# Fused transformer kernel: VectorE differences, rope sums and scalings as three-operand operations

**Profile.** One profiled execution on the slowest core, in us unless ns is written; L12 is line 12 of the kernel. 1 busy time (PEld: TensorE's weight loads), 2 busy tenths in 40 slices (PEclk: granted clock), 3 DMA queues, 4 the chain that ended last, 5 costly groups with the idle time before them and its releaser, 6 DMA issues.

```text
span 3015.0 us, 33747 instructions
## 1 busy us (share of the span) xinstructions
PE 2808.5 (93%) x13049; PEld 2263.9 (75%) x13049; DVE 1425.8 (47%) x2724; ACT 1120.0 (37%) x2095; POOL 994.5 (33%) x669
## 2 busy tenths in 40 slices
PE   5999998899999999999989998678899999999998
PEld 4788887678888788887877645446687888888887
DVE  5543445645546446364445467979524212212223
ACT  5111113444443444434434458854524212112124
POOL 2322223543434334344222353231213323223231
PEclk8999999999999999999989998789999999999999
DMA  5332332322222222122221110000111111111212
GB/s 205 91 98 70 94 91 86 100 73 67 58 58 71 58 57 65 50 70 58 58 77 42 71 58 14 8 1 1 63 42 42 42 56 49 42 53 40 62 35 78
DMA packets 302778, 185.22 MB, mean 61 GB/s; under 512 B 11743, under 2 KB 296987, under 8 KB 301339
## 3 DMA queue, kind: packets, MB, share of 16 engines
q1 hardware_dynamic: 301466, 178.88, 20.3%
q10 hardware_dynamic: 1152, 4.19, 0.4%
HBM read 169.77 MB, written 13.28 MB: 61 GB/s over the span
## 4 chain that ended last, share of the span: by engine, by line
PE 79%; DVE 9%; POOL 4%; ACT 3%; issue 3%; DMA 1%; SPq 1%; POOLq 0%; DVEq 0%; ACTq 0%
PE psum L1396 67%; PE psum L1512 3%; PE psum L1461 2%; DVE top_t L1979 2%; DVE work_t L1981 2%; PE psum L1490 1%; POOL w_lo_t L2469 1%; PE psum L1634 1%; PE psum L1529 1%; PE psum L1604 1%; POOL work_t L2518 1%; PE psum L1614 1%; SPq L2568 1%; POOL keep_t L2518 1%; DVE w_prob_t L2072 1%
## 5 line engine op out<-in xcount | busy, mean ns | idle before, releaser
L1396 PE MATMUL psum<-h_hi_t,w_hi_t 128*128 128x512 f32 x2576 | 1053.8, 409 | 48.5 <-POOL w_lo_t L2469 15.8
L1396 PE MATMUL psum<-h_hi_t,w_lo_t 128*128 128x512 f32 x2576 | 1018.5, 395 | 0.0
L1396 PE MATMUL psum<-h_lo_t,w_hi_t 128*128 128x512 f32 x2576 | 1017.9, 395 | 0.0
L2469 POOL TENSOR_TENSOR w_lo_t<-w_raw_t,w_hi_t 128x1024 fp32r<-128x1024 f32 (+4 forms) x223 | 486.3, 2181 | 1540.8 <-ACT w_hi_t L2134 1540.8
L1396 PEld LDWEIGHTS psum<-h_hi_t,w_hi_t 128*128 128x128 f32 x2576 | 493.2, 191 | 164.7 <-issue 32.4
L1396 PEld LDWEIGHTS psum<-h_hi_t,w_lo_t 128*128 128x128 f32 x2576 | 491.9, 191 | 107.7
L1396 PEld LDWEIGHTS psum<-h_lo_t,w_hi_t 128*128 128x128 f32 x2576 | 493.2, 191 | 98.6 <-issue 1.9
L2134 ACT ACTIVATE w_hi_t<-w_raw_t 128x1024 fp32r<-128x1024 f32 (+4 forms) x223 | 211.6, 949 | 389.4 <-PE psum L1396 211.2
L1778 DVE SCALAR_TENSOR_TENSOR x_t<-psum,mod_t,x_t 128x512 f32<-128x512 f32 x128 | 95.8, 750 | 296.7 <-PE psum L1396 296.7
L2259 ACT ACTIVATE prob_t<-prob_t,stat_t 128x256 f32<-128x256 f32 (+2 forms) x192 | 88.2, 460 | 239.6 <-DVE stat_t L1860 239.6
L1825 DVE TENSOR_TENSOR rot_t<-psum,cos_t 128x512 f32<-128x512 f32 x96 | 66.1, 689 | 185.5 <-PE psum L1396 183.6
(11 more groups left out here) (262 smaller groups left out, 3902.0 us busy)
## 6 DMA issues: line engine op xcount, KB each, us to landing
w_raw_t<-in_dil_w_in SPq DMA_DIRECT2D x64, 512.0 KB, 4.3
w_raw_t<-in_ada_w SPq DMA_DIRECT2D x48, 512.0 KB, 5.6
w_raw_t<-in_f_w_in SPq DMA_DIRECT2D x44, 512.0 KB, 3.9
w_raw_t<-in_conv_w_in SPq DMA_DIRECT2D x32, 512.0 KB, 4.3
w_raw_t<-in_w_mod SPq DMA_DIRECT2D x32, 512.0 KB, 5.6
w_first_t<-in_w_mod SPq DMA_DIRECT2D x8, 1024.0 KB, 14.1
x_park<-x_t SPq DMA_DIRECT2D x2, 4096.0 KB, 12.7
x_t<-x_park SPq DMA_DIRECT2D x16, 512.0 KB, 6.1
```

Of the source, the lines that this page charges most:

```text
L1396: done = e.matmul(bank_of(room), wp[:, s, k, :], ap[:, k, half_of(h)], start=(k == 0 and i == 0), stop=(k == kt - 1 and i == 2))
L2469: e.tensor_tensor(w_lo[:, s, 0:kt, :], w_raw[:, n % RAW, 0:kt, :], w_hi[:, s, 0:kt, :].bitcast(F32), ALU.subtract).then_inc(*up("w_lo", n))
```

**Timings so far.**

| | before |
|---|---|
| median of 3 runs | 3011.54 us |
| the profiled execution's own time | 3016.82 us |
| its span in the profile | 3015.0 us |
| TensorE matmul busy | 2808.5 us (93%) |
| VectorE busy | 1425.8 us (47%) |
| ScalarE busy | 1120.0 us (37%) |
| GpSimd busy | 994.5 us (33%) |
| share of the chain that ended last: TensorE / VectorE / GpSimd / ScalarE | 79% / 9% / 4% / 3% |
| mean granted TensorE clock | 0.966 |

**Reference program.**

```python
def apply_rope(x, cos, sin):
    ...
    x1, x2 = jnp.split(x.astype(jnp.float32), 2, axis=-1)
    return jnp.concatenate([x1 * cos - x2 * sin, x2 * cos + x1 * sin], axis=-1).astype(x.dtype)

def dilated_mixer(h, w_in, w_out, cos, sin):
    ...
    q = apply_rope(q.reshape(B, S, G, H, Dh), cos, sin)
    k = apply_rope(k.reshape(B, S, G, H, Dh), cos, sin)
    ...
    wts = jax.nn.softmax(jnp.stack(lses, axis=0), axis=0)
    o = jnp.sum(wts[..., None] * jnp.stack(outs, axis=0), axis=0)
    y = o.reshape(B, S, E).astype(h.dtype) * jax.nn.silu(z)
    return y @ w_out
```

**Change tried.** Of the two-operand operations of VectorE, five calls are written as `scalar_tensor_tensor`, which computes (in0 op0 scalar) op1 in1. The four that add, subtract or multiply two tensors take the constant 1.0 as their scalar. The row scaling, a `tensor_scalar` with a per-partition scalar before, keeps that scalar and takes a column of ones, broadcast along the row, as its second tensor. Order, waits, tiles and signals stay.

```diff
@@ -1828,13 +1828,15 @@
                     r, per = STRIDES[gi % G_RATES], HALF // STRIDES[gi % G_RATES]
                     sines, cosines = swp[:, b % 2, :], rot[:, b % 2, :]
                     q.wait_ge(*at("rope_swap", gi, j, h))
-                    e.tensor_tensor(sines, sines, sin[:, half_of(h)], ALU.mult).then_inc(*up("rope_sin", gi, j, h))
+                    e.scalar_tensor_tensor(out=sines, in0=sines, scalar=1.0, in1=sin[:, half_of(h)], op0=ALU.mult, op1=ALU.mult).then_inc(
+                        *up("rope_sin", gi, j, h))
                     to = qk[:, gi % 2, j, :].rearrange("p (c i) -> p i c", c=r)[:, h * per:(h + 1) * per, :]
                     if gi > 1:
                         q.wait_ge(*at("scores", *last_bundle(gi - 2)))
                     q.wait_ge(*at("rope_sin", gi, j, h))
-                    e.tensor_tensor(to, cosines.rearrange("p (i c) -> p i c", c=r), sines.rearrange("p (i c) -> p i c", c=r),
-                                    ALU.add).then_inc(*up("qk", gi, j, h))
+                    e.scalar_tensor_tensor(out=to, in0=cosines.rearrange("p (i c) -> p i c", c=r), scalar=1.0,
+                                           in1=sines.rearrange("p (i c) -> p i c", c=r), op0=ALU.mult, op1=ALU.add).then_inc(
+                        *up("qk", gi, j, h))
                 elif kind == "scores":
                     hd, j, room = a
                     g, tiles, width = tiles_of(j)
@@ -1897,7 +1899,8 @@
                     for u, t in enumerate(tiles):
                         _, n, off, _ = tile_plan(g, t)
                         row = prob[:, j, u * width + off:u * width + off + n]
-                        e.tensor_scalar(row, row, share[:, g, t:t + 1], None, ALU.mult).then_inc(*up("p", hd, j))
+                        e.scalar_tensor_tensor(out=row, in0=row, scalar=share[:, g, t:t + 1], in1=ones[:, 0:1].to_broadcast([P, n]),
+                                               op0=ALU.mult, op1=ALU.mult).then_inc(*up("p", hd, j))
                 elif kind == "gate":
                     hd, room = a
                     q.wait_ge(*at("o", hd, BUNDLES - 1))
@@ -1909,8 +1912,8 @@
                     k, h = a
                     if k % 2:
                         q.wait_ge(*at("d_hi", k, h))
-                        e.tensor_tensor(h_lo[:, k, half_of(h)], x[:, k, half_of(h)], h_hi[:, k, half_of(h)].bitcast(F32),
-                                        ALU.subtract).then_inc(*up("d_lo_v", k, h))
+                        e.scalar_tensor_tensor(out=h_lo[:, k, half_of(h)], in0=x[:, k, half_of(h)], scalar=1.0, in1=h_hi[:, k, half_of(h)].bitcast(F32),
+                                               op0=ALU.mult, op1=ALU.subtract).then_inc(*up("d_lo_v", k, h))
                 elif kind == "first_norm":
                     h, k, room = a
                     q.wait_ge(*at("spread", "dil", 0, h))
@@ -2086,8 +2089,9 @@
                     k, h = a
                     if k % 2 == 0:
                         q.wait_ge(*at("a_hi", k, h))
-                        e.tensor_tensor(h_lo[:, k, half_of(h)], q_all[:, k, half_of(h)], h_hi[:, k, half_of(h)].bitcast(F32),
-                                        ALU.subtract).then_inc(*up("a_lo_v", k, h))
+                        e.scalar_tensor_tensor(out=h_lo[:, k, half_of(h)], in0=q_all[:, k, half_of(h)], scalar=1.0,
+                                               in1=h_hi[:, k, half_of(h)].bitcast(F32),
+                                               op0=ALU.mult, op1=ALU.subtract).then_inc(*up("a_lo_v", k, h))
                 elif kind == "enter_ffn":
                     q.wait_ge(*at("product", out_items["lat"], 1))
                     q.wait_ge(*at("h_lo_v", "lat", 1, KD - 2))
```

**Effect.** The kernel needs nearly the same time, 0.23% more.

The kernel after the change took 3019.61 us (median of 16 runs, 3016.07 to 3024.27), the kernel before beside it 3012.49 us (16 runs, 3007.59 to 3017.13). The ratio is 1.0023 with a 95% interval of 1.0016 to 1.0029: slower by 7.1 us, a small loss, but clear of the spread.

What follows compares the result with a forecast made beforehand. The prediction took TensorE to bound the dilated layer, busy 194 to 197 us of each 200 us. Four calls cost nothing and the scaling's late turns add 1.5 us: 3011.5 + 1.5 = 3013 us, range 3006 to 3023 us.

Steps and rivals of the forecast that it cites:

- no measurable change as the likeliest case: Whole kernel: time within 0.2% of before, chance 0.75; faster by over 0.2% had 0.05, slower by over 0.2% had 0.20.
- That rope sums and differences cost nothing: VectorE's four two-tensor calls: three-operand form with constant scalar keeps their durations, 693 ns against 692 for 128x512.
- That the scaling grows by about 23 us of VectorE time: Row scaling in the dilated layer: 192 scalings take about 23 us more VectorE time, spread over 870 us.
- The estimates of 490 ns for 256 columns and 355 ns for 128: Row scaling on VectorE: three-operand durations estimated from 755 ns for 512 columns and 1285 for 1024, against about 345 and 274.
- two elements a cycle falling to one: Row scaling on VectorE: about two elements a cycle as a one-tensor operation, one with a second tensor.
- That 1.5 us of it reaches TensorE: TensorE's wait for scaled rows in the dilated layer: a few more late turns add 1.5 us.
- VectorE's idle half: Dilated layer: VectorE idles roughly 50 us in each 100, so about 3 us more per head should hardly reach TensorE.
- The rival that the scalings hold GpSimd back, to 3034 us: Scaling bursts delay TensorE and GpSimd's weight splits: half of 23 us shows, as much again lost; slower by over 0.2%: 0.20.

**Why the prediction was nearly right, and which term was too small.**

The forecast was 3013 us, no measurable change as the likeliest case, with 3006 to 3023 us as the range. The kernel took 3019.61 us: inside the range, but slower by 0.23% (0.16 to 0.29%), which had been given a chance of 0.20. Turns that come late for TensorE had been named, but at 1.5 us; that the range held is owed to its width.

**The main cause.** The row scaling, written with a second tensor, takes longer (median 477 ns for 345), and in one bundle of each head, the ninth of ten, this brings it behind the moment at which TensorE needs it. With this bundle's 32 scalings alone on three operands, and the other 160 as before, the kernel lost 6.9 us, as much as the whole change; with all but this bundle and the second one on three operands it lost nothing (3011.89 us against 3012.78). With the whole change kept but this bundle scaled earlier in VectorE's order, it took 3013.06 us against 3010.99, no longer a clear difference.

**That rope sums and differences cost nothing: right.** The kernel's own three-operand instructions with a constant scalar had shown 693 ns for 128x512 where the two-operand ones had 692. After the change the sine product has a median of 693 ns, and with these four calls alone changed the kernel took 3011.52 us against 3012.78. The sine product's mean had risen from 744 to 785 ns, but not by its form: with these four calls alone changed it is 746 ns, and with the scaling alone changed 783 ns.

**That the scaling grows by about 23 us of VectorE time: right in kind, a little low.** It grew by 27.8 us, from 122.3 to 150.1; the scalings of 128 columns, which wait for GpSimd most, grew by 8.5 us where 5.1 were forecast. The estimates of 490 ns for 256 columns and 355 ns for 128 were near: the median of all is 477 ns, the shortest 342. The reason given, two elements a cycle falling to one, fits these numbers: from 128 to 256 columns the old form goes from 274 to 345 ns, 0.55 ns a column, the new one from 342 to 477 ns, 1.05 ns a column (shortest of 128 columns, and the median of all, which most often have 256). The Trainium skill, page "VectorE: DVE Perf Modes", section "The perf-mode tier table", has the same step for fp32 in SBUF: twice the rate for `tensor_scalar`, the single rate for `tensor_tensor`. This trace shows that step with three operands: 477 ns beside 345.

**That 1.5 us of it reaches TensorE: the term that was mis-sized.** The measured loss was 7.1 us. The step reasoned with VectorE's idle half and with three waits of 1.5 us in all: idle time of an average. What decides is the slack at each single turn. In the kernel before, the four scalings of the ninth bundle ended 0.31 us before TensorE turned them, where no wait showed at all. After the change the turn follows 0.05 us behind them, so that the slack was about 0.25 us; growth above that shows, seven times in a run. And the growth was not 4 x 0.07 us, as four instructions of 128 columns would give, but 0.86 us (5.66 to 6.52), since the third scaling missed a gap between two GpSimd instructions, and the last two had to wait for one more of them. By these numbers the four longer durations alone (0.28 us) would hardly have passed the slack; no run had them without the alternation and in their old place. TensorE lost 0.66 us there per head, 4.6 us in seven heads. The rest is some 2.5 us. With only this bundle changed the kernel lost 6.9 us, so most of the rest comes with the same bundle. The traces put the loss into the layer itself: from the first to the last weight load of the turns, the profiled executions of the four kernels that lost time took 878.6 to 884.1 us (mean 881.6) and those of the other four 875.5 to 877.5 us (mean 876.8).

A part of the rest goes with TensorE's clock. Over the timed executions its mean granted clock was 0.9659 in the four kernels that lost time (49 executions) and 0.9672 in the others (87); the difference is several times its own uncertainty. A straight line through all of them gives 1.2 us more for each 0.001 of clock less, and 5.8 us between the two groups at equal clock. By that estimate 1.6 us of the loss stand beside a lower clock. Whether TensorE's new pauses brought that clock about is not shown, and about 1 us stays without a place.

**The rival that the scalings hold GpSimd back, to 3034 us: no.** GpSimd's weight splits took 486.3 us in both kernels, and TensorE's matmuls waited for them 22.4 us before and 20.9 us after, in 12 times each. The collision ran the other way: GpSimd's instructions lengthened VectorE's.

**What to carry to other kernels.**

An engine that is half idle isn't free to grow: look in the timeline at the few places where the bounding engine takes its results, and compare the end of the work with the start of the taker, also where the trace shows no wait. Here 0.25 us of slack at a turn that comes once per head decided, and not the half of its time that VectorE was idle. Where VectorE and GpSimd run at once on SBUF, a slightly longer instruction can cost the wait for a whole further instruction of the other engine: here 0.86 us where the four had grown by 0.28. Moving the work one step in program order gave back about 5 of the 7 us with the long form kept; the old form of the scaling gave back all of them.

**What the runs showed of the hardware.**

A three-operand operation with a constant scalar and both tensors in SBUF costs the same as a two-operand one: 693 against 692 ns for 128x512 fp32 in the median. A broadcast column of ones as second tensor is no cheap operand: the scaling takes 342 ns at least for 128 columns, where the one-tensor form takes 274.

Four scalings of 128x128, about 1.4 us of work with three operands (4 x 0.345), lasted 6.51 to 6.53 us where GpSimd ran beside them: in the first seven heads of all four kernels that have this form at the ninth bundle in its old place. On the old form, about 1.1 us of work, they lasted 5.65 to 5.67 us in the first seven heads of the three kernels that have it there. In the last head, with GpSimd idle, they took 1.13 to 1.14 and 0.87 us. With the bundle moved in front of GpSimd's instructions the mean of all 64 of this shape fell from 933 to 427 ns.
